# Two transformer layers on eight cores: weights laid out by partition, modulation blocks moved, gate rows by DMA

## The chip, the cores and the metric

The kernel runs on the eight cores of one Trainium2 chip, one batch element on each core, with no exchange between cores. The metric is the device time in microseconds of the slowest core for one execution.

## What is computed

Two layers, each a token mixer and a gated ConvFFN on 2048 latent tokens and 256 context tokens of width 1024. A conditioning vector gives, by one matrix `w_ada` (1024 x 6144) in each layer, six modulation vectors for the latent tokens and six for the context tokens: shift, scale and gate of either half of the layer.

```python
mod = silu(c) @ w_ada[l] + b_ada[l]
sh1, sc1, gt1, sh2, sc2, gt2 = split(mod, 6)       # the same for ctx, from c_ctx
h = rms_norm(x, g_pre_mix[l]) * (1 + sc1) + sh1
y = token_mixer(h, hc, w_in[l], ...)               # h @ w_in, window attention, conv, short conv, @ w_out
x = x + gt1 * rms_norm(y, g_post_mix[l])
h = rms_norm(x, g_pre_ffn[l]) * (1 + sc2) + sh2
x = x + gt2 * rms_norm(conv_ffn(h, w_up[l], w_ffn_dw[l], w_down[l]), g_post_ffn[l])
# ctx goes through the same with its own modulation, in the first layer alone
```

## The kernel before

Weights and x lie in DRAM as f32. Weights are loaded by POOL's DMA queue, which converts them to bf16; x, the scratch of the residual stream (`xs_scratch`) and small vectors go by SP's queue. A function `stage_order` writes out one list of steps for the whole program; each engine walks this list in order and does its own part of each step, with semaphore waits on the events it needs. So a step that waits holds up everything behind it on that engine. `merged` takes a step from each of several generators in turn, `balanced` in proportion to given weights.

The stages of a layer, in order:

- `ada`: the modulation. The 6144 columns come in blocks of 512 columns in layer 0 (12 blocks of 1 MB as written) and of 256 in layer 1 (24 of 512 KB), in two buffers (`WADA`). A block's columns are made with matmuls of the block as weights and two vectors (c and c_ctx) as the moving side. The first third (`ada_part` 0, 32 columns of `MODC`) gives shift and scale of the mixer half, the rest (`ada_part` 1) the ffn half and the gate gains `GCS`. POOL issues the load of block n+1 at the step of block n, after the matmuls of block n-1. Layer 0's blocks are merged with `premix`; layer 1's lie in layer 0's `ffn_up`.
- `premix`: x tiles of 128 tokens are loaded into three buffers (`XT`), squared and summed on ScalarE, scaled (rsqrt on POOL, product on VectorE), transposed by PE in groups of four tiles, and evicted with scale and shift into `HT`.
- `grows`: the gate rows. The gate must lie along the free dimension, the same on all partitions (`GB`, 128 x 2 x 1024). For each of 16 pieces VectorE multiplies the identity by a column of `GCS` (`DIAGF`, one buffer), PE multiplies it by ones in f32, and ScalarE copies four of them at a time from PSUM into `GB`. This is done for the mixer half (ahead of the projection) and for the ffn half (ahead of the down-projection), in both layers.
- `setup`: POOL loads the rotary tables and clears three buffers, VectorE builds 62 diagonals for the convolution.
- `proj`: eight column blocks of `w_in` (`BLOCKS`) in two buffers (`WIN`), over five groups of token columns: q and k with a rotary product (`rot`), then conformer, short convolution and v.
- `mixer`, then `ffn_up` in two halves (22 column pairs j, weights `WUP` in three buffers, a depthwise conv on VectorE, and the product `gt` on POOL) and `ffn_down`, whose steps `post` multiply by `GB`.

The weights in DRAM are the matrices row by row: a load of a block reads, for each of 128 partitions and each of 8 row groups k, one run of the block's width.

Of the kernel before, what the change touches and what calls it, by code (L numbers as in the profile page):

```python
# [12 lines left out]
D = 1024  # L13
# [136 lines left out]
def stage_order():  # L150
# [32 lines left out]
    def ada(l):  # L183
        bw = 512 if l == 0 else 256
        cpb = bw // 128
        step("ada_head", l=l)
        for blk in range(6 * D // bw):
            f_free = take("ps", 0 if l == 0 else 6, "modc", l, 1) if blk == 0 else None
            step("ada_blk", l=l, blk=blk, bw=bw, f=0 if l == 0 else 6, f_free=f_free, n=6 * D // bw, part=16 // cpb)
            yield  # L190
            if blk == 16 // cpb - 1:
                step("ada_part", l=l, part=0, f=0 if l == 0 else 6, blk=blk)
                yield
        step("ada_part", l=l, part=1, f=0 if l == 0 else 6, blk=6 * D // bw - 1)
        yield

    def grows(w, l):
        for r in range(2):
            for k in range(8):
                f = 1 + k // 4  # L200
                f_free = take("ps", f, "gb", w, l, r, k // 4) if k % 4 == 0 else None
                step("grow", sub=w, l=l, r=r, k=k, f=f, f_free=f_free, d_free=take("diagf", 0, "grow_mm", w, l, r, k),
                     gb_free=post_of.get("post"))
# [26 lines left out]
    def proj(l):  # L230
# [12 lines left out]
        load(0)  # L243
        for bi, (kind, idx, ch0, nch) in enumerate(BLOCKS):
            if bi + 1 < len(BLOCKS):
                load(bi + 1)
            buf = bi % 2
            n = None
            if kind == "v":
                for i in range(NT):  # L250
                    n = next_pj()
                    f, f_free = f6("v_hi", l, i)
                    step("v", l=l, bi=bi, i=i, n=n, f=f, f_free=f_free, buf=buf)
            elif kind == "qk":
                pend = None
                for ci in range(nch):
                    c = idx + ci
                    for g, (c0, N) in enumerate(COLTILES):
# [5 lines left out]
                        if g == 4:  # L264
                            step("qk", f_free=f_free, tb=None, **it)
                            continue
# [5 lines left out]
                        pend = it  # L272
                if pend is not None:
                    rot(pend)
            else:
                for g, (c0, N) in enumerate(COLTILES):
# [6 lines left out]
                    for e in ends:  # L283
# [5 lines left out]
                         t1=t1, t1_free=take("tmp", t1, *(("uc", l, idx, g) if kind == "conf" else ("pp", l, idx, g))))  # L289
            take("win", buf, "pj", n)  # L290
# [144 lines left out]

    for l in range(DEPTH):
# [24 lines left out]
def emit(known):  # L461
# [8 lines left out]
    d_wada = [dram("wada%d" % l, [D, 6 * D]) for l in range(DEPTH)]  # L470
    d_vec = [dram("vec%d" % l, [128, NV]) for l in range(DEPTH)]
    d_win = [dram("win%d" % l, [D, NCW * 128]) for l in range(DEPTH)]
    d_sink = [dram("sink%d" % l, [128, 8]) for l in range(DEPTH)]
    d_wout = [dram("wout%d" % l, [D, D]) for l in range(DEPTH)]
    d_wup = [dram("wup%d" % l, [D, 2 * DFF]) for l in range(DEPTH)]
    d_wdn = [dram("wdn%d" % l, [DFF, D]) for l in range(DEPTH)]
    d_out = dram("out", [SEQ, D], kind="ExternalOutput")
    d_xs = dram("xs_scratch", [NTOK, D], kind="Internal")

    st = contextlib.ExitStack()  # L480
    with st:
# [13 lines left out]
        IDENTF = sb("IDENTF", [128, 128], F32)  # L495
# [11 lines left out]
        DIAGF = sb("DIAGF", [128, 128], F32)  # L507
# [74 lines left out]
        def pe_program(pe):  # L582
# [9 lines left out]
            def ada_blk(l, blk, bw, f, f_free, part, **_):  # L592
                if blk == 0:
                    w.wait_ge(*after("ccb"))
                    free(f_free)
                if blk == part:
                    w.wait_ge(*after("modc", l, 0))
# [7 lines left out]

            def grow(w_, l, r, k, f, f_free):
                free(f_free)
                w.wait_ge(*after("const"))
                w.wait_ge(*after("diagf", w_, l, r, k))
                mm(psf[f][:, (k % 4) * 128:(k % 4 + 1) * 128], ONESF[:], DIAGF[:], True, True).then_inc(  # L610
                    *mark("grow_mm", w_, l, r, k))
# [123 lines left out]
            def down(l, half, t, hf, yb, y, f_free):  # L735
# [4 lines left out]
                for k in range(NFF):  # L740
# [3 lines left out]
            through({"ada_blk": ada_blk, "grow": lambda sub, l, r, k, f, f_free, **_: grow(sub, l, r, k, f, f_free),  # L744
                     "tr": tr, "qk": qk, "conf": conf, "short": conf, "v": v, "rot": rot, "conv": conv, "mean": mean,
                     "var": var, "gsq": gsq, "att": att, "wout_mm": wout_mm, "up": up, "down": down})

        def act_program(act):
# [28 lines left out]

            def grow(w_, l, r, k, f, gb_free):
                if k % 4 == 3:
                    free(gb_free)  # L780
                    w.wait_ge(*after("grow_mm", w_, l, r, k))
                    run(GB[:, r, (k // 4) * 512:(k // 4 + 1) * 512], psf[f][:, :], AF.Copy).then_inc(*mark("gb", w_, l, r, k // 4))
# [123 lines left out]
            def gt(l, half, p, ub, width, ns, **_):  # L906
# [4 lines left out]
            through({"ada_head": ada_head, "grow": lambda sub, l, r, k, f, gb_free, **_: grow(sub, l, r, k, f, gb_free),  # L911
                     "norm": norm, "tr": tr, "qk": qk, "conf": conf, "short": short, "v": v, "cvb": cvb, "cen": cen,
# [39 lines left out]

# [443 lines left out]
```

## Time and profile before

| | us |
|---|---|
| median of 3 runs | 2868.08 |
| lowest and highest of them | 2861.06, 2972.26 |
| profiled execution, its own time | 2858.27 |
| its span on the slowest core (first to last instruction) | 2856.4 |
| spans of the eight cores | 2837.4 to 2856.4 |
| PE busy | 2038.3 (71%) |
| ACT, DVE, POOL busy | 1154.6, 1123.2, 648.1 |

All rows below are from that one execution, on the slowest core. Times are from the first instruction; the profiled execution's own time is 1.9 us longer than its span. Names in rows: PE is TensorE, DVE VectorE, ACT ScalarE, POOL GpSimd; L590 is the helper that issues every matmul, L618 the transposes, L763 every ScalarE activation. `BIG` is one large buffer out of which most tiles are cut (WIN, WADA of layer 0, WUP and others), `XN` holds layer 1's WADA.

### The profile page before, as it was taken

Reading aid. Unit: us, or ns where it says so; the run is one execution under the profiler, and the core shown is the slowest. Engines: PE = TensorE matmul, PEld = TensorE weight load, DVE = VectorE, ACT = ScalarE, POOL = GpSimd, SP = SyncE. Lnnn points to the kernel's source line nnn. Section 1 sums busy time; section 2 is a strip of 40 time slices with the busy share of each in tenths; the row PEclk is TensorE's granted clock in tenths of the full one; section 3 lists DMA queues with packets and bytes.
Section 4 is the critical chain, followed back from the end, with each engine's and each line's share of the span. In section 5 each row is a group of like instructions: output and inputs, shape, how many; then the busy total and the mean of one; then the engine's idle time right before and its main releaser. Section 6 shows DMA issues by size and latency. Waiting matters only on the chain.

```text
span 2856.4 us, 34638 instructions; the slowest of 8 cores (2837.4 to 2856.4 us)
## 1 busy us (share of the span) xinstructions
PE 2038.3 (71%) x10683; PEld 994.4 (35%) x10794; DVE 1123.2 (39%) x2197; ACT 1154.6 (40%) x2179; POOL 648.1 (23%) x570
## 2 busy tenths in 40 slices
PE   0259756656646668686999759666666578987998
PEld 0134422222313344333554324322222245543543
DVE  0153232223133555412993153222223257831971
ACT  1422354545554333222552322354645545521541
POOL 1132001020212333122442232001020233422432
PEclk9999877776877888797999869877776899989999
DMA  9623201010115878323552323201010276515652
GB/s 169 144 39 41 34 1 45 15 59 1 59 45 87 137 89 108 49 68 87 64 69 53 99 49 41 34 1 51 9 59 1 64 126 107 67 30 126 75 67 96
DMA packets 177603, 183.09 MB, mean 64 GB/s; under 512 B 9616, under 2 KB 149264, under 8 KB 177168
## 3 DMA queue, kind: packets, MB, share of 16 engines
q0 software_dynamic: 153952, 97.66, 25.9%
q1 hardware_dynamic: 23472, 83.21, 9.2%
q8 instruction: 92, 1.51, 0.2%
q14 instruction: 87, 0.71, 0.1%
HBM read 242.85 MB, written 35.65 MB: 97 GB/s over the span
## 4 chain that ended last, share of the span: by engine, by line
PE 53%; DVE 12%; ACT 11%; issue 10%; DMA 9%; POOL 4%; DVEq 0%; ACTq 0%; POOLq 0%; SPq 0%; another core or an unknown queue 0%
PE psf L590 51%; DVE BIG L932 5%; ACT BIG L763 4%; DMA BIG<-wada 3%; DMA XN<-wada 3%; ACT TMP L763 2%; POOL XT L1191 2%; DMA BIG<-wup 2%; ACT JUNK L763 2%; DVE TMP L932 2%; ACT HT L763 1%; DVE XN L928 1%; POOL STAT L1121 1%; ACT TMPB L763 1%; PE psf L618 1%
## 5 line engine op out<-in xcount | busy, mean ns | idle before, releaser
L590 PE MATMUL psf<-BIG 128*128 128x512 bf16 (+7 forms) x3514 | 866.6, 396 | 191.4 <-DVE TMP L932 60.3
L590 PE MATMUL psf<-HT,BIG 128*128 128x386 bf16 (+5 forms) x4937 | 933.8, 350 | 54.0 <-DMA BIG<-wup 46.3
L932 DVE SCALAR_TENSOR_TENSOR BIG<-psf,VEC,BIG 128x384 f32<-128x384 f32 (+3 forms) x968 | 587.8, 626 | 221.1 <-ACT BIG L763 178.8
L590 PEld LDWEIGHTS psf<-HT,BIG 128*128 128x128 bf16 x4960 | 494.5, 100 | 473.7 <-issue 103.9
L590 PEld LDWEIGHTS psf<-BIG 128*128 128x128 bf16 (+1 forms) x3590 | 349.3, 104 | 657.6 <-issue 392.4
L763 ACT ACTIVATE BIG<-psf,VEC 128x384 f32<-128x384 f32 (+2 forms) x484 | 284.9, 590 | 440.9 <-PE psf L590 434.4
L1121 POOL TENSOR_TENSOR STAT<-STAT,NHALF 128x1 f32<-128x1 f32 x138 | 76.0, 550 | 1247.5 <-DVE STAT L929 1247.3
L763 ACT ACTIVATE BIG<-psf 128x256 bf16<-128x256 f32 (+4 forms) x556 | 213.6, 431 | 294.6 <-PE psf L590 284.4
L1223 POOL TENSOR_TENSOR BIG<-BIG 128x1152 bf16<-128x1152 bf16 (+1 forms) x88 | 197.1, 2239 | 526.1 <-DVE BIG L932 436.8
L618 PE MATMUL psf<-IDENT,XN 128*128 128x128 bf16 x560 | 77.0, 276 | 196.0 <-DVE XN L928 164.6
L763 ACT ACTIVATE JUNK<-XT 128x1024 bf16<-128x1024 f32 x70 | 73.9, 1056 | 278.1 <-POOL XT L1191 217.2
L1191 POOL TENSOR_TENSOR XT<-XT,TMP 128x512 f32<-128x512 f32 x136 | 169.2, 1265 | 73.6 <-DVE TMP L932 70.8
L763 ACT ACTIVATE JUNK<-psf 128x512 bf16<-128x512 f32 x136 | 81.3, 598 | 254.6 <-PE psf L590 251.2
L590 PE MATMUL psf<-TMPB,ONESB 128*128 128x512 bf16 (+1 forms) x96 | 45.8, 509 | 175.9 <-ACT TMPB L763 160.2
L924 DVE TENSOR_TENSOR STAT<-STAT 128x1 f32<-128x1 f32 x68 | 13.6, 199 | 364.9 <-ACT JUNK L763 364.9
L763 ACT ACTIVATE HT<-psf,AB 128x512 bf16<-128x512 bf16 (+1 forms) x152 | 106.7, 742 | 105.9 <-PE psf L618 105.6
L763 ACT ACTIVATE BIG<-BIG 64x512 f32<-64x512 f32 (+3 forms) x160 | 140.4, 877 | 6.6
L618 PEld LDWEIGHTS psf<-IDENT,XN 128*128 128x128 bf16 x560 | 48.4, 119 | 227.1 <-issue 224.0
L932 DVE SCALAR_TENSOR_TENSOR TMP<-psf,STAT,GB 128x512 f32<-128x512 f32 x136 | 95.8, 746 | 65.7 <-POOL STAT L1121 65.7
L924 DVE TENSOR_TENSOR BIG<-psf,BIG 64x512 bf16<-64x512 f32 (+1 forms) x72 | 47.4, 658 | 176.4 <-ACT BIG L763 175.9
L929 DVE TENSOR_SCALAR STAT<-STAT 128x1 f32<-128x1 f32 x138 | 21.0, 153 | 213.7 <-ACT JUNK L763 206.1
L928 DVE TENSOR_SCALAR XN<-XT,STAT 128x1024 bf16<-128x1024 f32 x70 | 73.0, 1043 | 76.8 <-POOL STAT L1121 76.8
(74 smaller groups left out, 1122.1 us busy)
## 6 DMA issues: line engine op xcount, KB each, us to landing
BIG<-wup POOLq DMA_DIRECT2D x88, 512.0 KB, 7.1
XT<-xs_scratch SPq DMA_DIRECT2D x54, 512.0 KB, 4.9
xs_scratch<-XT SPq DMA_DIRECT2D x52, 512.0 KB, 3.0
XT<-x SPq DMA_DIRECT2D x32, 512.0 KB, 4.4
BIG<-wada POOLq DMA_DIRECT2D x12, 1024.0 KB, 14.2
XN<-wada POOLq DMA_DIRECT2D x24, 512.0 KB, 9.2
BIG<-wdn POOLq DMA_DIRECT2D x4, 2816.0 KB, 28.2
out<-XT SPq DMA_DIRECT2D x16, 512.0 KB, 3.7
```

What stands on the lines that cost most here:

```text
L590: return pe.matmul(out, lhsT, rhs, start=start, stop=stop, skip_group_check=True)
L618: i = pe.transpose(psb[f][:, t * 128:(t + 1) * 128], XN[:, t, k * 128:(k + 1) * 128], IDENT[:])
L763: return act.activation(out=out, in_=in_, func=func, **kw)
L924: return dve.tensor_tensor(out=out, in0=in0, in1=in1, op=op)
L928: return dve.tensor_scalar(out=out, in0=in0, scalar1=s1, scalar2=None, op0=op0)
L929: return dve.tensor_scalar(out=out, in0=in0, scalar1=s1, scalar2=s2, op0=op0, op1=op1)
L932: return dve.scalar_tensor_tensor(out=out, in0=in0, scalar=s, in1=in1, op0=op0, op1=op1)
L1121: return pool.tensor_tensor(out=out, in0=in_, in1=NHALF[:, 0:1], op=ALU.pow)
L1191: pool.tensor_tensor(out=x, in0=x, in1=TMP[t1[hf]][:, :], op=ALU.add).then_inc(*mark("res", u, hf))
L1223: pool.tensor_tensor(out=GT[:, j, 0:width], in0=CROW[ub][:, 0:width], in1=CROW[ub + 1][:, 0:width], op=ALU.mult).then_inc(*mark("gt", l, h ...
```

## The change

It has three parts.

1. Every weight matrix is rearranged on the host so that what one load brings to one partition is contiguous in DRAM (`by_partition`): a run of 16 KB for a layer 0 modulation block and 8 KB for a layer 1 block and an up-projection block, where a load read eight runs of 2 KB or 1 KB for each partition.
2. In layer 0, the first four modulation blocks and `ada_part` 0 stand alone at the front; the other eight and `ada_part` 1 are dealt out within `proj`, which now yields after each of its steps, and their sums go to PSUM bank 7. The first two `win` loads are issued ahead of `premix` in both layers.
3. `grows` is gone. SP stores the gate gains of a layer to a DRAM scratch (`gates`, in pieces of 4 bytes), and reads two rows of it back, broadcast to all partitions, into `GB`: for the mixer half behind `proj`, for the ffn half behind the mixer, each after the last `post` that used `GB`.

```diff
     for l in range(DEPTH):
...
+        rest_of_ada = None
         if l == 0:
-            mg = ada(0)
+            rest_of_ada = ada(0)
             for _ in range(5):
-                next(mg)
-            merged([mg, premix(0, [0, 1, 2, 3, 4])])
+                next(rest_of_ada)
+            early_win(l)
+            merged([premix(0, [0, 1, 2, 3, 4])])
         else:
+            early_win(l)
             merged([premix(l, [2])])
-        grows(0, l)
         step("setup", l=l)
-        proj(l)
+        if l == 0:
+            balanced([(proj(l), 50), (rest_of_ada, 12)])
+        else:
+            merged([proj(l)])
+        gates(0, l)
         step("wout_ld", l=l, w_free=[freed.get(("win", b)) for b in range(2)])
...
         balanced([(rest, 30), (itertools.islice(up0, 21), 21)])
+        gates(1, l)
         balanced([(ada(l + 1) if l + 1 < DEPTH else None, 26), (up0, 45)])
-        grows(1, l)
         ffn_down(l, 0)
...
             def ada_ld(l, blk, bw):
...
-                wv = d_wada[l].rearrange("(k p) n -> p k n", p=128)
-                pool.dma_start(out=WADA[l][blk % 2], in_=wv[:, :, blk * bw:(blk + 1) * bw]).then_inc(
+                wv = d_wada[l][:, blk * 8 * bw:(blk + 1) * 8 * bw].rearrange("p (k n) -> p k n", n=bw)
+                pool.dma_start(out=WADA[l][blk % 2], in_=wv).then_inc(
                     *landed("wada%d" % (blk % 2), l, blk))
...
+            def gates(sub, l, gb_free):
+                if sub == 0:
+                    w.wait_ge(*after("gc", l))
+                    sp.dma_start(out=d_g[l].rearrange("a (k p) -> p a k", p=128),
+                                 in_=GCS[l % 2][:].rearrange("p (a k) -> p a k", k=8),
+                                 allow_slow_non_contiguous=True).then_inc(*landed("gates", l))
+                    w.wait_ge(*after("gates", l))
+                if gb_free is not None:
+                    w.wait_ge(*after(*gb_free))
+                rows = d_g[l][2 * sub:2 * sub + 2, :].rearrange("a n -> (a n)")
+                sp.dma_start(out=GB[:].rearrange("p a n -> p (a n)"), in_=rows.partition_broadcast(128)).then_inc(*landed("gb", l, sub))
...
+def by_partition(w, cuts):
+
+    v = np.asarray(w).reshape(-1, 128, w.shape[1])
+    parts = [v[:, :, a:b].transpose(1, 0, 2).reshape(128, -1) for a, b in zip(cuts[:-1], cuts[1:])]
+    return np.ascontiguousarray(np.concatenate(parts, 1))
```

The loads of `win`, `wout`, `wup` and `wdn` change in the same way as that of `wada`, with the layouts to match.

## Rows read from the trace of the kernel before

**Rows 1.** The page: the chain by line, and the DMA engines' busy tenths in 40 slices.
```profile
PE psf L590 51%; DVE BIG L932 5%; ACT BIG L763 4%; DMA BIG<-wada 3%; DMA XN<-wada 3%; ACT TMP L763 2%; POOL XT L1191 2%; DMA BIG<-wup 2%; ACT JUNK L763 2%; DVE TMP L932 2%; ACT HT L763 1%; DVE XN L928 1%; POOL STAT L1121 1%; ACT TMPB L763 1%; PE psf L618 1%
...
DMA  9623201010115878323552323201010276515652
```
**Rows 2.** Timeline of layer 0's front: start, us, engine, line, what [idle before it, releaser].
```profile
41.03 0.19 DVE L924 TENSOR_TENSOR MODC<-psf,VEC 128x32 f32<-128x32 f32 x1 [41.03 <-PE psf L590]
...
52.96 1.06 ACT L763 ACTIVATE JUNK<-XT 128x1024 bf16<-128x1024 f32 x1 [38.94 <-DMA XT<-x]
...
126.97 0.71 PE L618 MATMUL psf<-IDENT,XN 128*128 128x128 bf16 x5 [3.54 <-DVE XN L928]
...
143.95 0.71 PE L618 MATMUL psf<-IDENT,XN 128*128 128x128 bf16 x5 [3.88 <-DVE XN L928]
...
154.29 10.88 DVE L928 TENSOR_SCALAR XN<-XT,STAT 128x1024 bf16<-128x1024 f32 x1 [0.80 <-POOL STAT L1121]
...
154.72 4.06 POOL L1160 MEMSET BIG<- 128x4728 bf16 x1
...
188.90 10.16 DVE L928 TENSOR_SCALAR BIG<-IDENT,VEC 128x128 bf16<-128x128 bf16 x62
...
190.04 4.90 PE L590 MATMUL psf<-HT,BIG 128*128 128x512 bf16 x15 [0.22 <-issue]
```
**Rows 3.** Timeline of layer 1's front: first gate-row matmul and first projection matmul.
```profile
1671.32 0.74 PE L590 MATMUL psf<-DIAGF,ONESF 128*128 128x128 f32 x2
...
1691.93 4.88 PE L590 MATMUL psf<-HT,BIG 128*128 128x512 bf16 x15 [0.22 <-issue]
```
**Rows 4.** Timeline ahead of three down-projections: POOL's last product, PE's first matmul.
```profile
1185.29 2.36 POOL L1223 TENSOR_TENSOR BIG<-BIG 128x1152 bf16<-128x1152 bf16 x1 [5.58 <-DVE BIG L932]
...
1209.18 3.19 PE L590 MATMUL psf<-BIG 128*128 128x512 bf16 x7 [0.22 <-issue]
...
1526.56 4.04 PE L590 MATMUL psf<-BIG 128*128 128x512 bf16 x9 [5.82 <-POOL BIG L1223]
...
2514.03 2.36 POOL L1223 TENSOR_TENSOR BIG<-BIG 128x1152 bf16<-128x1152 bf16 x1 [5.55 <-DVE BIG L932]
...
2535.92 4.44 PE L590 MATMUL psf<-BIG 128*128 128x512 bf16 x15 [0.22 <-issue]
```
**Rows 5.** Layer 1's modulation: PE's waits (total, times, longest), then the timeline.
```profile
PE psf L590 <- DMA XN<-wada: 57.6, 11, 14.1
...
982.31 1.81 POOL L1140 DMA_DIRECT2D XN<-wada  x2
...
1021.21 6.40 PE L590 MATMUL psf<-HT,BIG 128*128 128x385 bf16 x24
...
1174.89 8.08 PE L590 MATMUL psf<-HT,BIG 128*128 128x385 bf16 x48
```
**Rows 6.** Windows: length, busy of PE, PEld, DVE, ACT, POOL, granted clock, DMA share, GB/s.
```profile
20.00:40.00 20.00, 2.66 (x90) 2.49 (x88) 0.00 (x0) 0.00 (x0) 2.62 (x3) 1.00 1.13 153
155.00:164.00 9.00, 0.00 (x0) 0.00 (x0) 9.00 (x1) 0.00 (x0) 9.00 (x3) 1.00 0.61 117
165.00:174.00 9.00, 5.52 (x23) 3.05 (x23) 1.53 (x5) 4.08 (x8) 1.51 (x2) 1.00 0.89 110
```
**Rows 7.** Timeline of VectorE: its first use of the gate rows in layer 0.
```profile
468.90 1.41 DVE L932 SCALAR_TENSOR_TENSOR TMP<-psf,STAT,GB 128x512 f32<-128x512 f32 x2 [0.88 <-POOL STAT L1121]
```
**Rows 8.** Timeline: a modulation block on PE; a q/k step on PE and its rotary add on POOL.
```profile
86.58 1.03 PE L590 MATMUL psf<-CCB,BIG 128*128 128x2 bf16 x32
...
205.86 1.89 PE L590 MATMUL psf<-HT,BIG 128*128 128x512 bf16 x8
...
207.57 1.27 POOL L1175 TENSOR_TENSOR BIG<-TMP 128x512 bf16<-128x512 f32 x1 [0.68 <-DVE TMP L924]
```
**Rows 9.** DMA issues: count, KB as written, median us from issue to landing.
```profile
BIG<-rope POOLq DMA_DIRECT2D x2, 1024.0 KB, 8.8
```
**Rows 10.** Timeline of PE: the first up-projection matmul of layer 0's second half.
```profile
1344.49 5.78 PE L590 MATMUL psf<-HT,BIG 128*128 128x450 bf16 x15 [14.14 <-DMA BIG<-wup]
```

More of the change, by code:

```diff
@@ L184, in ada, with gates @@
         bw = 512 if l == 0 else 256
-        cpb = bw // 128
+        part = 16 // (bw // 128)
+        f = 0 if l == 0 else 6
         step("ada_head", l=l)
         for blk in range(6 * D // bw):
-            f_free = take("ps", 0 if l == 0 else 6, "modc", l, 1) if blk == 0 else None
-            step("ada_blk", l=l, blk=blk, bw=bw, f=0 if l == 0 else 6, f_free=f_free, n=6 * D // bw, part=16 // cpb)
+            f_free = None
+            if blk == 0:
+                f_free = take("ps", f, "modc", l, 0)
+            if blk == part:
+                f = 7 if l == 0 else 6
+                f_free = take("ps", f, "modc", l, 1)
+            step("ada_blk", l=l, blk=blk, bw=bw, f=f, f_free=f_free, n=6 * D // bw)
             yield
-            if blk == 16 // cpb - 1:
-                step("ada_part", l=l, part=0, f=0 if l == 0 else 6, blk=blk)
+            if blk == part - 1:
+                step("ada_part", l=l, part=0, f=f, blk=blk)
                 yield
-        step("ada_part", l=l, part=1, f=0 if l == 0 else 6, blk=6 * D // bw - 1)
+        step("ada_part", l=l, part=1, f=f, blk=6 * D // bw - 1)
         yield
[L197 to L203, printed above, removed]
+    def gates(w, l):
+        step("gates", sub=w, l=l, gb_free=post_of.get("post"))
     def norm_tile(u, t, gid):
@@ L469, in emit @@
     d_perm = dram("perm", [128, 128])
[L470 removed]
+    d_wada = [dram("wada%d" % l, [128, 48 * D]) for l in range(DEPTH)]
     d_vec = [dram("vec%d" % l, [128, NV]) for l in range(DEPTH)]
[L472 removed]
+    d_win = [dram("win%d" % l, [128, 8 * NCW * 128]) for l in range(DEPTH)]
     d_sink = [dram("sink%d" % l, [128, 8]) for l in range(DEPTH)]
[L474 to L476 removed]
+    d_wout = [dram("wout%d" % l, [128, 8 * D]) for l in range(DEPTH)]
+    d_wup = [dram("wup%d" % l, [128, 16 * DFF]) for l in range(DEPTH)]
+    d_wdn = [dram("wdn%d" % l, [128, NFF * D]) for l in range(DEPTH)]
     d_out = dram("out", [SEQ, D], kind="ExternalOutput")
     d_xs = dram("xs_scratch", [NTOK, D], kind="Internal")
+    d_g = [dram("gates%d" % l, [4, D], kind="Internal") for l in range(DEPTH)]
     st = contextlib.ExitStack()
@@ L590, in mm, with ada_blk @@
                 return pe.matmul(out, lhsT, rhs, start=start, stop=stop, skip_group_check=True)
[L592 to L597, printed above, removed]
+            def ada_blk(l, blk, bw, f, f_free, **_):
+                w.wait_ge(*after("ccb"))
+                free(f_free)
                 w.wait_ge(*after("wada%d" % (blk % 2), l, blk))
@@ L742, in down @@
                 i.then_inc(*mark(*y))
-            through({"ada_blk": ada_blk, "grow": lambda sub, l, r, k, f, f_free, **_: grow(sub, l, r, k, f, f_free),
-                     "tr": tr, "qk": qk, "conf": conf, "short": conf, "v": v, "rot": rot, "conv": conv, "mean": mean,
+            through({"ada_blk": ada_blk, "tr": tr, "qk": qk, "conf": conf, "short": conf, "v": v, "rot": rot, "conv": conv, "mean": mean,
                      "var": var, "gsq": gsq, "att": att, "wout_mm": wout_mm, "up": up, "down": down})
@@ L910, in act_program @@
             w.wait_ge(*after("const"))
-            through({"ada_head": ada_head, "grow": lambda sub, l, r, k, f, gb_free, **_: grow(sub, l, r, k, f, gb_free),
-                     "norm": norm, "tr": tr, "qk": qk, "conf": conf, "short": short, "v": v, "cvb": cvb, "cen": cen,
+            through({"ada_head": ada_head, "norm": norm, "tr": tr, "qk": qk, "conf": conf, "short": short, "v": v, "cvb": cvb, "cen": cen,
                      "rs": rs, "swish": swish, "gsq": gsq, "grs": grs, "att": att, "att_out": att_out, "post": post,
@@ L1180, in wout_ld @@
                     free(e)
-                pool.dma_start(out=WOUT[:, :, :], in_=d_wout[l].rearrange("(k p) n -> p k n", p=128)).then_inc(*landed("wout", l))
+                pool.dma_start(out=WOUT[:, :, :], in_=d_wout[l].rearrange("p (k n) -> p k n", n=D)).then_inc(*landed("wout", l))
             def post(u, t1, **_):
```

66 lines of the change are left out of this document (26 added, 40 removed).

## The prediction

> **What bounds the kernel now.** I read the page's chain by line first, then its slices, then the timeline of the stretches that stand out. Half of the chain is TensorE's matmuls, which the change leaves as they are; what it can win lies in the small entries: DMA of wada (3% and 3%) and of wup (2%), and pieces of VectorE and ScalarE [rows 1]. The slices say where the DMA engines are busiest: the first two of 40 (71 us each), with 9 and 6 tenths, and again slices 13 to 16, with 5 to 8 [rows 1].
>
> **The front of layer 0** [rows 2]. The first 32 modulation columns are added at 41.03: four of the twelve wada blocks have to land before any scale exists. From then on POOL's queue alternates a wada load, which waits for the matmuls of two blocks before, with the power op that each tile's norm needs; the fourth x tile's square starts at 52.96. Once the blocks are through, the groups of four tiles run freely: the last transposes of two of them start at 126.97 and 143.95, 17.0 us a group, a chain of square, norm, x load and eviction. The last context tile's norm takes 10.88 us at 154.29, since POOL's memsets (4.06 us and two more) run beside it. Then come the gate rows, sixteen rounds of VectorE building a diagonal and PE multiplying it, with one DIAGF buffer, and the first projection matmul at 190.04.
>
> **The same gate rows elsewhere.** In layer 1 they stand between 1671.32 and 1691.93 [rows 3]: 20.6 us, so layer 0's transposes end near 190.04 − 20.6 = 169.4. Ahead of the down-projections, POOL's last product ends at 1185.29 + 2.36 = 1187.7 and the first matmul comes at 1209.18; in layer 1 it is 2514.03 + 2.36 against 2535.92. Ahead of a second half's down-projection there are no gate rows, and the matmul follows that product directly (5.82 us of idle, released by it) [rows 4].
>
> **Layer 1's modulation** lies in layer 0's up-projection, from 982.31 to 1174.89 + 8.08 = 1183, 201 us. PE waits 57.6 of them for wada, in 11 waits; after a wait 24 matmuls take 6.40 us, where 48 take 8.08 without one [rows 5].
>
> **The change, part by part,** against the profiled run's 2858.27 us (span 2856.4).
>
> *1. Gate rows leave the engines, at four places.* Layer 1's start: −20.6. The ops that build the convolution's diagonals (10.16 us of VectorE from 188.90 [rows 2]) move ahead with it, from under the first projection groups, whose rotary products wait for VectorE, to under the last transposes; I take 2 for that: −22. Down-projections: 1209.18 − 1188.2 = −21 and 2535.92 − 2516.9 = −19. Layer 0's is inside part 2. Added on SP's queue: per layer a store of 16 KB in 4096 pieces of 4 bytes, and two broadcast reads of 1 MB. No row shows such pieces. They are 256 per engine; the win loads moved a 512-byte piece in some 66 ns of an engine (110 GB/s at 0.89 over 16) [rows 6], so about 17 us, at three times that 50. The cover: in layer 0 the gains exist after step 34 of the projection's 49, and VectorE first reads GB at 468.90 [rows 7], after the whole projection, the convolution and a tile of attention. SP's wait has only the tail's x loads behind it, needed as late. For the down-projections the read is issued after the mixer's last tile, ahead of the wada waits at 1021 [rows 5], over 180 us early. So I cost it at 0; it would cost time only above 100 us.
>
> *2. Four blocks instead of twelve ahead of layer 0's projection.* From 20 to 40 us only wada moved, 153 GB/s as written with the engines full (share 1.13) [rows 6]. At 175 (part 4) four blocks, 4.2 MB, take 24 us instead of 27, and their issue is shorter: scales at 36.5 instead of 41 (bounds 32 and 41). From there the fourth x tile needs 11.9 us today, sharing the engines with wada; it will share them with block 5 and two win loads, I take 10, and 3 to its transposes: 49.5. Three groups at 17.0 give 100.5; from there to the last transpose 169.4 − 143.95 = 25.5 as today, the memsets included: projection from 126 instead of 190.04, **−64** (−56 to −72). The win loads are on POOL ahead of the norms and cost them two issues.
>
> *3. Eight blocks inside the projection.* PE now shows them: 32 matmuls in 1.03 us [rows 8], 8.2 in all, which DMA waits hid until now. The code deals them out after steps 1, 5, 9, 13, 17, 21, 26 and 30 of 49. A q/k step is eight matmuls in 1.89 us and a rotary one, so four and a block bring PE back after some 8.7. Block n+1 is loaded from block n's place in POOL's queue, behind a rotary add that ends 3 us after PE passed (207.57 + 1.27 against 205.86) [rows 8], and lands 8.8 us later if it behaves like rope, the same size in 16 KB runs [rows 9]: 11.8 against 8.7. A block that waits 3.1 gives the next load that much of a start, so every second one waits: two or three of 3.1, and slower matmuls behind each, some 9 us. Less 2 for the diagonals: **+15** (+6 to +35). In the conv and short steps PE comes back later and nothing waits.
>
> *4. Contiguous weights in the up-projections.* As written, rows of 1 KB (win) moved at 110/0.89 = 124 GB/s of full engines, runs of 16 KB (rope) at 117/0.61 = 192 [rows 6]; the new runs are 8 KB, I take 175, nearer rope. The Trainium skill ("DMA: Bandwidth & Descriptors", Specifications) says that 512 B are enough for line rate; by that rule this part would be nothing, and the two windows speak against it. A 512 KB load shrinks from 4.1 to 2.9 us of the engines; those that PE waits for have about one more ahead of them: 2.2 each, some 22 for eleven, and 8 for the slow restarts (2.4 each) of waits that vanish: **−30** (−10 to −60). The first wup load of a half (14.14 us of PE idle [rows 10], four such starts): 2 each, **−8** (0 to −14).
>
> The sum: −22 −21 −19 −64 +15 −30 −8 = −149, so 2709 for an execution like the profiled one. The median of the runs shown lies 10 us above that execution, the lowest 3; I add 5: **2714**.
>
> **Rivals.**
> *A. Contiguous runs give nothing:* the bytes are the limit, not the pieces. Then part 4 is −2 instead of −38, the scales come at 41 and the projection waits 4 more: −104, 2759. For it: 153 GB/s as written is 306 read. Against: rope's 0.61. 20%.
> *B. The wada waits vanish altogether,* when a load fits behind one up step. 15 products of 8.1 and 24 blocks of 0.4 make 131 us of the 201; −65 instead of −30: 2679. 20%.
> *C. The projection starves,* a wait in place of those removed: loads beside win take twice rope's time, 3 + 17.6 against 8.7, on average 6 for six blocks, and six slow restarts: +54 instead of +15, 2753. 10%.
> *D. Slower: the new layout loads badly.* Today the 128 partitions of a row read neighbouring addresses; afterwards each has a stream of its own, 32 to 192 KB from the next. If that halved the 124 to 62 GB/s, the 20.4 MB of the modulation stretch (24 blocks, 15 wup loads) would take 329 us instead of 201, +128 in place of −30, and the front and the loads in the projection some 100 more: about 2970. It turns slower than before below some 78. Against it: rope's partitions lie 16 KB apart, and it is the fastest load here. The Trainium skill (same page, "Latency and other measured facts") tells of such halving at a pitch of 4 MiB and of next to none at 512 KiB; by it this case would not come. 3%.
> My forecast: 47%.
>
> **How the numbers follow.** The favourable bounds added up come to 2661, the unfavourable to 2770; A, B and C lie inside, so **2662 to 2770** leaves out D and the corner. A change of 2% (57 us) is about what a measurement of this kernel can tell from none. All cases but D end under 2811: faster 0.95, within 2% 0.03, slower 0.02.
>
> **What would show it.** The projection's first matmul near 126 in layer 0 and no f32 matmul left; down-projections within 1 us of POOL's last product; eight groups of 128x2 matmuls in the projection, with waits under 4 us; GB landed long before VectorE asks; wada waits in the up-projection near 30 in sum. I am wrong if loads take as long to land as now (A), or if the projection waits over 20 us for wada (C).

## The result, and the profile after

The changed kernel takes 2764 to 2769 us where the kernel before took 2861 to 2868 beside it: **ratio 0.9658, interval 0.9623 to 0.9693**. That is 98 us off by the ratio and 94 in the two profiled executions, where 149 were forecast; 2714 was predicted, and 2768 lies just under the top of the range, 2770. Some executions here, of every kernel, were up to 7% longer with the cores of one die at a lower clock; times and ratios in this text are of the others. The profiled execution took 2763.93 us (span 2762.4, core 4; before 2856.4).

The starts of TensorE's stages in the two timelines cut the span into ten stretches. The first two lines of this table say where the 94 us came from; the others (e1 to e11) belong to the experiments below.

| kernel | front | projection | mixer | modulation | to down | down, half 1 | layer-1 start | layer-1 proj, mixer | layer-1 half 0 | end | span |
|---|---|---|---|---|---|---|---|---|---|---|---|
| before | 190.0 | 133.3 | 668.3 | 183.3 | 34.2 | 317.4 | 165.4 | 595.2 | 349.5 | 219.7 | 2856.4 |
| after | 129.7 | 159.4 | 664.9 | 169.2 | 13.0 | 316.8 | 156.7 | 593.8 | 338.6 | 220.3 | 2762.4 |
| e1 | 183.4 | 135.9 | 660.5 | 167.9 | 33.7 | 316.7 | 164.7 | 595.9 | 358.6 | 220.9 | 2838.2 |
| e2 | 189.1 | 136.0 | 671.7 | 182.1 | 13.4 | 318.0 | 163.4 | 597.0 | 332.2 | 219.9 | 2822.9 |
| e3 | 132.4 | 164.7 | 672.0 | 182.4 | 13.0 | 317.2 | 159.1 | 595.3 | 331.9 | 219.8 | 2787.8 |
| e4 | 128.3 | 176.8 | 663.7 | 168.6 | 33.7 | 316.0 | 164.7 | 595.8 | 360.0 | 221.4 | 2829.0 |
| e5 | 130.9 | 149.7 | 665.5 | 166.3 | 13.9 | 316.8 | 145.4 | 596.5 | 340.2 | 220.1 | 2745.3 |
| e6 | 129.0 | 156.3 | 666.2 | 170.5 | 13.0 | 316.9 | 167.9 | 594.0 | 340.9 | 220.3 | 2775.1 |
| e7 | 128.8 | 159.4 | 666.8 | 167.1 | 13.4 | 317.7 | 155.7 | 591.4 | 331.8 | 221.2 | 2753.3 |
| e8 | 129.3 | 152.2 | 665.9 | 169.5 | 13.9 | 316.2 | 145.7 | 597.0 | 328.0 | 221.2 | 2739.0 |
| e9 | 129.3 | 142.1 | 664.9 | 138.0 | 13.8 | 317.1 | 146.7 | 597.5 | 331.7 | 221.6 | 2702.7 |
| e10 | 129.4 | 140.1 | 667.2 | 139.4 | 13.9 | 298.1 | 146.1 | 597.8 | 316.9 | 223.2 | 2672.1 |
| e11 | 132.4 | 145.1 | 672.0 | 153.1 | 15.9 | 300.5 | 145.5 | 597.9 | 317.5 | 221.8 | 2701.6 |

"Front" ends at the first projection matmul, "projection" at the first convolution matmul, "mixer" at the first block of layer 1's modulation, "modulation" at the end of its last. "To down" ends at the first down-projection matmul, "layer-1 start" runs from the second half's down-projection to layer 1's first projection matmul, and "layer-1 half 0" from its first up-projection to that of half 1.

The chain by line and the DMA slices of after (compare [rows 1]). TensorE's share fell; VectorE's and the x loads' (`XT<-xs_scratch`) entries are new or larger.

```profile
PE psf L604 45%; DVE BIG L928 11%; ACT BIG L766 4%; ACT TMP L766 3%; POOL XT L1175 2%; DMA XN<-wada 2%; ACT JUNK L766 2%; DMA BIG<-wada 2%; DMA XT<-xs_scratch 2%; DVE TMP L928 2%; DMA BIG<-wup 2%; ACT HT L766 1%; DVE XN L924 1%; POOL STAT L1105 1%; ACT TMPB L766 1%
...
DMA  8467101010115666223332452101010264324433
```

Layer 0's front and projection in the timeline of after (start, us, engine, line, what [idle before it, releaser]); it answers to [rows 2]. The scales come no earlier than before, the projection starts 60 us earlier, and inside it stand three waits for wada and one, the longest, for win.

```profile
41.09 0.19 DVE L920 TENSOR_TENSOR MODC<-psf,VEC 128x32 f32<-128x32 f32 x1 [41.09 <-PE psf L604]
...
129.69 3.57 PE L604 MATMUL psf<-HT,BIG 128*128 128x512 bf16 x8
...
151.95 0.94 PE L604 MATMUL psf<-CCB,BIG 128*128 128x2 bf16 x32 [2.58 <-DMA BIG<-wada]
163.14 0.94 PE L604 MATMUL psf<-CCB,BIG 128*128 128x2 bf16 x32 [3.52 <-DMA BIG<-wada]
182.99 0.94 PE L604 MATMUL psf<-CCB,BIG 128*128 128x2 bf16 x32 [2.89 <-DMA BIG<-wada]
255.51 25.75 PE L604 MATMUL psf<-HT,BIG 128*128 128x512 bf16 x120 [6.77 <-DMA BIG<-win]
```

That win load (768 KB) was issued at 225.94, and 0.2 us later SyncE issued the store of the gate columns. The chain of after, and then the windows of after (DMA share and GB/s are the last two columns), show what met: 29.4 us for the load, the DMA engines at 0.90 of their time, and 25 GB/s moved.

```profile
225.94 29.43 DMA BIG<-win
```

```profile
225.00:245.00 20.00, 20.00 (x96) 9.22 (x95) 3.39 (x14) 3.64 (x7) 0.53 (x1) 1.00 0.90 25
...
20.00:40.00 20.00, 2.98 (x97) 2.84 (x98) 0.00 (x0) 0.00 (x0) 3.37 (x5) 1.00 1.01 157
...
950.00:1120.00 170.00, 132.55 (x1024) 76.95 (x1025) 100.41 (x167) 61.74 (x95) 49.61 (x49) 0.87 0.65 115
```

The second window answers to [rows 6]: 157 GB/s where 153 were, with the engines full in both. The third is layer 1's modulation; the waits of after there sum to 42.5 us, in as many pieces as before [rows 5]:

```profile
PE psf L604 <- DMA XN<-wada: 42.5, 11, 9.7
```

At the start of layer 1 (compare [rows 3]) the DMA issues of core 4 from 1530 to 1620 us (KB each, median us to landing) show the store again, and x loads of 11.8 us and win loads of 30.5 beside it:

```profile
XT<-xs_scratch SPq DMA_DIRECT2D x6, 512.0 KB, 11.8
BIG<-win POOLq DMA_DIRECT2D x2, 512.0 KB, 30.5
...
gates<-GC SPq DMA_DIRECT2D x1, 16.0 KB, 37.3
```

The premix of layer 1 waits for those x loads. The down-projection of layer 0 (compare [rows 4]) starts 0.4 us behind the end of GpSimd's last product (1133.48 + 2.36), within the 1 us forecast; the 5.03 us in its row are TensorE's idle time before it. The first up-projection of half 1 waits for wup as long as before [rows 10]:

```profile
1583.72 1.06 ACT L766 ACTIVATE JUNK<-XT 128x1024 bf16<-128x1024 f32 x1 [9.69 <-DMA XT<-xs_scratch]
1588.93 1.06 ACT L766 ACTIVATE JUNK<-XT 128x1024 bf16<-128x1024 f32 x1 [4.06 <-DMA XT<-xs_scratch]
...
1133.48 2.36 POOL L1207 TENSOR_TENSOR BIG<-BIG 128x1152 bf16<-128x1152 bf16 x1 [5.95 <-DVE BIG L928]
1136.19 4.42 PE L604 MATMUL psf<-BIG 128*128 128x512 bf16 x10 [5.03 <-POOL BIG L1207]
...
1271.54 2.03 PE L604 MATMUL psf<-HT,BIG 128*128 128x450 bf16 x5 [13.98 <-DMA BIG<-wup]
```

One more new wait stands in layer 1's half 0. GpSimd's residual add waits for an x load issued together with the second half of w_down:

```profile
2257.45 0.54 POOL L1198 DMA_DIRECT2D BIG<-wdn  x1
2275.74 2.48 POOL L1175 TENSOR_TENSOR XT<-XT,TMP 128x512 f32<-128x512 f32 x2 [8.65 <-DMA XT<-xs_scratch]
```

### The profile page after: what moved, and what is told of

It is laid out like the page before. It is cut to its first block, busy times and chain, and to the rows that moved or that the text cites. A ratio compares the mean times of both kernels' runs of the same rounds, so it can differ in the third digit from the quotient of the medians.

```text
span 2762.4 us, 34255 instructions; the slowest of 8 cores (2737.2 to 2762.4 us)
## 1 busy us (share of the span) xinstructions
PE 2015.9 (73%) x10666; PEld 964.8 (35%) x10666; DVE 1103.9 (40%) x2133; ACT 1144.4 (41%) x2163; POOL 599.4 (22%) x568
## 4 chain that ended last, share of the span: by engine, by line
PE 46%; DVE 17%; ACT 11%; issue 10%; DMA 10%; POOL 4%; DVEq 0%; ACTq 0%; POOLq 0%; SPq 0%
PE psf L604 45%; DVE BIG L928 11%; ACT BIG L766 4%; ACT TMP L766 3%; POOL XT L1175 2%; DMA XN<-wada 2%; ACT JUNK L766 2%; DMA BIG<-wada 2%; DMA XT<-xs_scratch 2%; DVE TMP L928 2%; DMA BIG<-wup 2%; ACT HT L766 1%; DVE XN L924 1%; POOL STAT L1105 1%; ACT TMPB L766 1%
## 5 line engine op out<-in xcount | busy, mean ns | idle before, releaser
L604 PE MATMUL psf<-BIG 128*128 128x512 bf16 (+6 forms) x3590 | 884.3, 399 | 161.6 <-DVE TMP L928 59.6
L928 DVE SCALAR_TENSOR_TENSOR BIG<-BIG,VEC,TMP 128x512 bf16<-128x512 bf16 (+1 forms) x72 | 47.9, 717 | 121.0 <-ACT TMP L766 120.9
## 6 DMA issues: line engine op xcount, KB each, us to landing
BIG<-wdn POOLq DMA_DIRECT2D x4, 2816.0 KB, 22.8
```

What stands on the lines that cost most here:

```text
L604: return pe.matmul(out, lhsT, rhs, start=start, stop=stop, skip_group_check=True)
L928: return dve.scalar_tensor_tensor(out=out, in0=in0, scalar=s, in1=in1, op0=op0, op1=op1)
```

## The experiments

The theory after reading the two traces: the store in 4-byte pieces is not free, since it holds the DMA engines while win and x loads are under way; a contiguous w_down delays an x load; and contiguity shortens fewer waits than its transfer rate promised. The rival: the early win loads, or the contiguous layout as a whole, crowd the x loads, and the store is a bystander.

### One part alone, and one part taken back

**e1**, the kernel before with the new layouts of all five weights and nothing else; the other loads change in the manner of this one:

```diff
-                wv = d_wada[l].rearrange("(k p) n -> p k n", p=128)
-                pool.dma_start(out=WADA[l][blk % 2], in_=wv[:, :, blk * bw:(blk + 1) * bw])...
+                wv = d_wada[l][:, blk * 8 * bw:(blk + 1) * 8 * bw].rearrange("p (k n) -> p k n", n=bw)
+                pool.dma_start(out=WADA[l][blk % 2], in_=wv)...
```

> The kernel before with the weights laid out contiguous per partition and nothing else. Theory 1 (contiguity shortens the layer-1 modulation stage alone, where the waits for wada fell from 57.6 to 42.5 us, and nothing at the front, where the scales stood at 41.03 before and 41.09 after): 15 us off, 2849 us beside 2864 for before, ratio 0.995. Theory 2 (the large contiguous runs also slow SyncE's x loads, which landed in 14.9 us instead of 4.8 at the layer-1 start): no gain, 2864 us or up to 15 more. The prediction on record had 38 us off: 2826.

Measured: 2839 to 2844 us, ratio 0.9929 [0.9897, 0.9961]: 20 us off. The table gives front −6.6, mixer −7.8 (the first w_up loads lie in its last steps, and TensorE's waits for them fell from 11.7 to 7.7 us; what gives the rest was not tested), modulation −15.5, and layer 1's half 0 **+9.1**: GpSimd there waits 13.1 us for x beside w_down (timeline of e1).

```profile
2335.84 2.48 POOL L1196 TENSOR_TENSOR XT<-XT,TMP 128x512 f32<-128x512 f32 x2 [13.13 <-DMA XT<-xs_scratch]
```

So contiguity gives something, against rival A, and takes some back, against the forecast.

**e2**, the kernel before with the gate rows by DMA and nothing else:

```diff
-        grows(0, l)
         step("setup", l=l)
-        proj(l)
+        merged([proj(l)])
+        gates(0, l)
...
+        gates(1, l)
         balanced([(ada(l + 1) if l + 1 < DEPTH else None, 26), (up0, 45)])
-        grows(1, l)
```

> The kernel before with the gate rows by store and broadcast read and nothing else. The prediction on record, where the two transfers are free, has 62 us off by the three places (22, 21, 19): 2802 us beside 2864. Theory 1 (the store in 4096 pieces of 4 bytes holds the DMA engines for about 40 us in each layer): 13 us of it are given back at the layer-1 start, where the premix waits for x, and up to 7 in layer 0's projection: 2815 to 2822 us, ratio 0.983 to 0.985.

Measured: 2824 us, ratio 0.9882 [0.982, 0.9945], 34 us off: less than either theory said. "To down" fell by 20.8 and layer 1's half 0 by 17.3, as forecast. The start of layer 1 fell by 2.0 only, though the gate rows' 20.6 us are gone from it: the last square of its premix comes 6.8 us later behind the down-projection's start (133.9 against 127.1), and then TensorE waits for win, whose load is issued behind the premix and which the gate rows had covered (timeline of e2):

```profile
189.14 5.88 PE L594 MATMUL psf<-HT,BIG 128*128 128x512 bf16 x15 [16.02 <-DMA BIG<-win]
...
1673.79 5.95 PE L594 MATMUL psf<-HT,BIG 128*128 128x512 bf16 x15 [11.67 <-DMA BIG<-win]
```

Layer 0 shows the same, at a place that the 62 us did not count: its gate rows are gone too, and the front fell by 0.9 us only, since the first projection matmul waits 16.0 us for win (first line).

**e3**, the changed kernel with the old layouts (e1's diff backwards).

> The changed kernel with the old row-wise layout of all five weights. Theory 1 (contiguity is worth 15 us in the layer-1 modulation stage and a few us of wada waits in layer 0's projection): 2783 to 2793 us beside 2768 for the changed kernel, ratio to before 0.972 to 0.975. Theory 2 (the large runs cost the x loads what they gain elsewhere): 2768 us, 0.966, or below, with x loads at the layer-1 start back near 4.8 us.

Measured: 2785 to 2789 us, with one run of 2820 that widens the interval to 0.9786 [0.9667, 0.9905]; some 20 us slower than the changed kernel by three of the four times. Theory 2 falls: beside the front (+2.7) the stretches that get longer are again projection, mixer and modulation (+5.3, +7.2, +13.2), and layer 1's half 0 gets shorter by 6.7. At the layer-1 start a square still waits 14.8 us for x: the layout isn't what slows those.

**e4**, the changed kernel with the gate rows on the engines again:

```diff
+        if l > 0:
+            gates(0, l)              # grows of before: VectorE, TensorE, ScalarE
         step("setup", l=l)
...
+        if l == 0:
+            gates(0, l)
...
         balanced([(ada(l + 1) if l + 1 < DEPTH else None, 26), (up0, 45)])
+        gates(1, l)
```

> The changed kernel with the gate rows made on TensorE, VectorE and ScalarE again (layer 0's first set behind the projection, where the gate columns are first there; layer 1's first set ahead of the diagonals, as before). If the two transfers are free, their removal gives nothing back and the engines' work costs 22 + 21 + 19 us and some 20 more behind layer 0's projection: 2850 us beside 2768. Theory 1 (the 4-byte store costs 6.8 us of win wait and about 13 us at the layer-1 start): 20 us less, about 2830 us; and the win load issued beside wada in the projection then lands in under 15 us instead of 29.4, and the layer-1 x loads in 5 to 8 us instead of 14.9.

Measured: 2826 to 2831 us, ratio 0.9893 [0.9858, 0.9928], 60 us more than the changed kernel by the times and 67 by the ratios; theory 1 said some 2830. The win load that took 29.4 us lands in 6.9, the wait for win shrinks from 6.8 to 2.0 us, and the premix's last square stands 126.9 us behind the down-projection's start, as in the kernel before (127.1; changed kernel 139.0). The early win loads are still there, so they don't delay the x loads.

### The store, the early win loads, and w_down

**e5**: the same store in pieces of 512 bytes. TensorE turns the 128x32 gate columns by one f32 matmul against the identity, ScalarE copies the result out of PSUM.

```diff
+                mm(psf[f][0:32, 0:128], GCS[l % 2][:, 0:32], IDENTF[:], True, True).then_inc(*mark("gtr", l))
...
-                    sp.dma_start(out=d_g[l].rearrange("a (k p) -> p a k", p=128),
-                                 in_=GCS[l % 2][:].rearrange("p (a k) -> p a k", k=8),
-                                 allow_slow_non_contiguous=True)...
+                    sp.dma_start(out=d_g[l].rearrange("a (k p) -> (a k) p", p=128), in_=GROW[0:32, :])...
```

> The changed kernel with the gate columns turned by one TensorE matmul against an identity and one ScalarE copy, and the 16 KB stored in 32 pieces of 512 bytes in place of 4096 of 4; the store of both layers is issued at about the same points as in the changed kernel. Theory 1 (the 4-byte pieces hold the DMA engines): the store lands in under 4 us, the win load that took 29.4 us in under 12, the wait of 6.8 us for win goes, the last square of the layer-1 premix stands 127 us behind the start of the down-projection as in the kernel before, not 139: 18 us off, 2748 to 2752 us beside 2768. Theory 2 (it is the early win loads and wada that crowd the x and win loads, not the store): 2766 to 2770 us.

Measured: 2746 to 2749 us, ratio 0.9600 [0.9585, 0.9615], at the lower edge of theory 1's range: **the piece size of a 16 KB store is worth 17 us by the ratios, 20 by the times**. The projection lost 9.7 us and the layer-1 start 11.3. DMA issues of e5, first the whole run, then core 4 from 1530 to 1620 us as above for the changed kernel:

```profile
BIG<-win POOLq DMA_DIRECT2D x4, 768.0 KB, 6.4
...
gates<-GROW SPq DMA_DIRECT2D x2, 16.0 KB, 3.2
```

```profile
XT<-xs_scratch SPq DMA_DIRECT2D x6, 512.0 KB, 5.5
...
BIG<-win POOLq DMA_DIRECT2D x2, 512.0 KB, 9.8
...
gates<-GROW SPq DMA_DIRECT2D x1, 16.0 KB, 5.1
```

The two stores landed in 1.4 and 5.1 us (40.7 and 37.3 in the changed kernel) with the same bytes, and the x and win loads beside the second in 5.5 and 9.8 us instead of 11.8 and 30.5. In layer 0 this store goes out some 35 us later than in the changed kernel (260.70 against 226.14), since TensorE turns the columns only then, so there its place changed too; in layer 1 it comes at the same point, right behind the premix's last x load.

**e6**: layer 1's first two win loads behind the premix again, the 4-byte store kept.

```diff
         else:
-            early_win(l)
             merged([premix(l, [2])])
         step("setup", l=l)
+        if l > 0:
+            early_win(l)
```

> The changed kernel with layer 1's two first win loads issued behind the premix and rope, as in the kernel before; the store in 4-byte pieces stays. Theory 1 (the store alone slows the x loads): the last square of the layer-1 premix still stands 133 us or more behind the start of the down-projection (127 in the kernel before, 139 in the changed one), total 2764 to 2770. Theory 2 (early win): 127 us, and 12 us off: 2756.

Measured: 2769 to 2777 us, ratio 0.9690 [0.9671, 0.9710], 9 us slower than the changed kernel by the ratios, where theory 1 said about the same and theory 2 faster. The premix's last square stands 138.8 us behind the down-projection's start, so the store alone delays it: the rival falls. And without the early issue win is next, as in e2. The two waits of e6, on ScalarE and TensorE:

```profile
1589.56 1.06 ACT L767 ACTIVATE JUNK<-XT 128x1024 bf16<-128x1024 f32 x1 [15.75 <-DMA XT<-xs_scratch]
```

```profile
1619.82 5.81 PE L605 MATMUL psf<-HT,BIG 128*128 128x512 bf16 x16 [11.26 <-DMA BIG<-win]
```

**e7**: w_down alone in the old layout.

```diff
-                    wdv = d_wdn[l].rearrange("p (k n) -> p k n", n=D)
+                    wdv = d_wdn[l].rearrange("(k p) n -> p k n", p=128)
```

> The changed kernel with w_down alone in the old row-wise layout (4 KB runs in place of 44 KB). Theory 1 (the contiguous w_down load delays an x load beside it, on which the residual add and the output projection of layer 1 wait 8.65 us): that wait goes, the stretch from the first up-projection of layer 1 to its half 1 takes 332 us in place of 338.6, and the total is 2760 to 2763. Theory 2 (the stretch is longer for another weight or by chance): 2766 to 2772, as contiguity gives w_down nothing else.

Measured: four runs 2754 to 2761 us, one 2782, ratio 0.9656 [0.9619, 0.9693]: in the times alone no difference from the changed kernel can be told. The trace shows what changed: the x load issued with w_down's second half lands in 9.4 us instead of 18.1, the add behind it no longer waits for x, and layer 1's half 0 takes 331.8 us instead of 338.6 (timeline of e7).

```profile
2253.53 1.08 POOL L1198 DMA_DIRECT2D BIG<-wdn  x1
2264.25 2.49 POOL L1175 TENSOR_TENSOR XT<-XT,TMP 128x512 f32<-128x512 f32 x2 [1.06 <-DVE TMP L928]
```

**e8**: both repairs, e5 and e7.

> Both together: the store in 32 pieces of 512 bytes and w_down row-wise. If the two mechanisms are separate, their gains add: 2741 to 2745 us, ratio to before 0.957 to 0.959. If they are one (the DMA engines busy with either), no better than the larger of the two.

Measured: 2737 to 2742 us, ratio 0.9575 [0.9559, 0.9591]; 7 us less than e5 by the ratios (the intervals overlap a little), and layer 1's half 0 at 328.0 against 340.2. Against e7 the projection and the layer-1 start fell by 7.2 and 10.0, the store's share again. The gains add.

### Why contiguity gave so little in the modulation stretch

As written, the stretch moved 106 GB/s at a DMA share of 0.84 (126 per full engines), and the changed kernel 115 at 0.65 (177): the rate that the forecast took, 175, is there. The window of before, to be held against the third one of after above:

```profile
985.00:1170.00 185.00, 134.09 (x1021) 77.17 (x1022) 100.72 (x167) 61.81 (x95) 60.73 (x48) 0.85 0.84 106
```

TensorE's waits fell by a quarter only (57.6 to 42.5), though the engines now stand idle a third of the time; e9 and e10 test how far the waits are a matter of the time of issue.

**e9**, on e8: GpSimd issues block n+2 right behind the matmuls of block n, not at block n+1's place in its queue, behind another w_up pair's products.

```diff
-                if blk + 1 < n:
+                first = 4 if l == 0 else 0
+                if blk <= first and blk + 1 < n:
                     ada_ld(l, blk + 1, bw)
+                if blk >= first and blk + 2 < n:
+                    ada_ld(l, blk + 2, bw)
```

> The kernel of the two repairs (32-piece store, w_down row-wise; 2741 us) with each wada load of the layer-1 stage, and of layer 0's blocks from the sixth on, issued one block earlier: right behind the matmuls that free its buffer, no longer at the next block's place in GpSimd's queue. Theory 1 (contiguity gained 14 us there and not 30 because PE waits for the distance from issue to landing, with the DMA engines at a share of only 0.65, and not for their rate): the waits for wada in the layer-1 stage fall from about 42 to under 20 us and those in the projection from 8 to under 4; 25 us off, 2712 to 2722. Theory 2 (the rate of the transfers is the limit): the waits stay within 5 us of 42, total 2735 to 2743.

Measured: 2704 to 2712 us, ratio 0.9476 [0.9451, 0.9500], 28 us less than e8 by the ratios, a little more than theory 1 said. The modulation stretch took 138.0 us instead of 169.5, its waits 23.1 instead of 43.8, where theory 1 wanted under 20; in the projection the waits for wada are gone, and one of 2.8 us for win has come. Waits for the stage (us in total, times, longest) and window of the stretch, first e8 and then e9:

```profile
PE psf L614 <- DMA XN<-wada: 43.8, 11, 11.9
947.00:1117.00 170.00, 137.02 (x1057) 79.46 (x1058) 102.94 (x171) 63.37 (x98) 48.96 (x47) 0.88 0.63 111
```

```profile
PE psf L614 <- DMA XN<-wada: 23.1, 7, 11.1
936.00:1074.00 138.00, 125.07 (x1054) 75.82 (x1055) 103.25 (x172) 64.23 (x99) 49.50 (x48) 0.96 0.83 137
```

The waits give 20.7 of the 31.5 us. The rest is TensorE's busy time for the same work, 125.1 us instead of 137.0: between fewer waits its granted clock was 0.96 in the mean instead of 0.88.

**e10**, on e9: the first two w_up loads of each second half are issued ahead of the first half's down-projection.

```diff
     def ffn_up(l, half, banks, js):
...
-        step("up_head", l=l, half=half, js=js, wup_free=[freed.get(("wup", b)) for b in range(2)])
+        if half == 0:
+            up_head(l, half, js)
...
+        up_head(l, 1, list(range(NFF)))
         ffn_down(l, 0)
         merged([ffn_up(l, 1, (0, 1, 2, 3), list(range(NFF)))])
```

> As the one before, and besides it the first two w_up loads of each second half are issued ahead of the first half's down-projection and not behind its last residual add in GpSimd's queue. Theory 1 (PE's 14 us of idle at both starts is the landing time of loads issued too late, 200 to 250 GB/s for three at once with the engines full, so that contiguity alone could not shorten it): both waits fall from 13 to 14 us to under 5, 18 to 24 us less than the run before: 2690 to 2700. Theory 2 (something else holds the second half): no change against the run before.

Measured: 2673 to 2676 us, ratio **0.9359 [0.9331, 0.9386]**, 33 us less than e9 by the ratios and more than expected: TensorE goes into either half 1 without a wait, the stretches that end in half 1's first matmul lost 16.2 and 14.7 us, and the first half 1 another 2.8. This is the best kernel, 184 us under the kernel before beside it (2857 to 2859) and some 93 under the changed one.

**e11**, e10 with all five weights row-wise.

> The kernel with all repairs (32-piece store, early wada and w_up loads; 2674 us) with all five weights in the old row-wise layout. Theory 1 (contiguity helps only where a load's landing time is waited for; with the loads issued early most of it is hidden, and what is left is the stretch of layer 1's modulation, where the DMA engines stood at 0.84 of their time row-wise): the layer-1 stage takes 140 to 150 us instead of 139, total 2676 to 2692. Theory 2 (the row-wise loads are limited by the DMA engines' rate, and a lead cannot help them): the layer-1 stage stays above 165 us, total 2698 or more.

Measured: 2698 to 2703 us, ratio 0.9433 [0.9401, 0.9464]: 21 us slower than e10 by the ratios, above what theory 1 allowed, and the stretch took 153.1 us where theory 2 said 165 or more. Both hold in part. Issuing early shortens the stretch by 29 us in the old layout too (182.4 in e3), and what is left of the layout is 13.7. The windows within that stretch, first e10 and then e11, end in granted clock, DMA share and GB/s:

```profile
940.00:1075.00 135.00, 123.97 (x1013) 74.53 (x1012) 101.27 (x169) 62.85 (x97) 48.53 (x46) 0.95 0.78 137
```

```profile
952.00:1100.00 148.00, 125.62 (x1019) 75.01 (x1016) 101.88 (x170) 62.91 (x97) 60.40 (x47) 0.94 1.01 125
```

Row-wise and issued early, the loads keep the DMA engines full, 1.01 for 125 GB/s; contiguous, 0.78 does for 137. So the lead takes what was a matter of issue, and then, row-wise, the engines' rate is the limit, which is theory 2's mechanism. The layouts are worth some 20 us in three settings (e1, e3, e11; in the last of the four weights without w_down, which is row-wise in e10 too).

## Why the prediction was wrong

**Part 1, the gate rows.** The down-projections' steps hold: "to down" fell by 21.2 (−21 forecast), layer 1's by 17.8 (−19) once w_down is row-wise (e7). The start of layer 1 fell by 8.7 where −22 was forecast; with the cheap store it falls by 20.0 (e5), so the step was right and something paid it back. **The first step that failed is "I cost it at 0"**, of the two added transfers. The size was right: 17 to at most 50 us was estimated for the store, and it took 37 to 41 on the profiled core. The cover was wrong: I asked who waits for GB (nobody, at any time) and not who shares the DMA engines. The store cost 9.7 us in the projection, through a win load, and 11.3 in layer 1, through x loads: 21 of the missing 55 (7.2 and 10.0 between e7 and e8, the same repair on another kernel). The Trainium skill ("DMA: Bandwidth & Descriptors", Specifications) says that a transfer under 512 B is read, modified and written; the runs agree that such pieces are dear, 39.0 us against 3.2 (medians of two) for the same 16 KB, and no trace shows the reading.

**Part 2, the front.** −60.3 for −64: the projection starts at 129.7, forecast 126. The scales didn't move to 36.5: from 20 to 40 us full engines moved 157 GB/s, not the 175 I took, and 153 before [rows 6]. Everything behind them came as worked out: the fourth tile's transposes 13.0 us behind the scales (at 54.07), three groups of 16.7 us each, and 25.5 us from there to the projection.

**Part 3, eight blocks in the projection.** The stretch grew by 26.1. Without the store's 9.7 it is +16.4, the forecast +15, and the waits are the three that were worked out (2.6, 3.5 and 2.9 us for "two or three of 3.1"). e9 shows that they too were a matter of when the next load is issued.

**Part 4, contiguous weights, is the second step that failed; it was mis-sized**: −14.1 for −30 in the modulation stretch, where e1 alone has −15.5. At the four starts of the halves −8 was forecast, 2 each; the waits there fell by 0.2 and 0.4 us at the halves 1 (13.98 for 14.14 [rows 10]) and, inside the mixer stretches, by 3.5 and 2.7 at the halves 0. That comes near −8 in sum, but as another kernel with the same layout of w_up (e7) shows nothing of it (43.8 us for 43.2 before), it is not to be told from chance. The price per load was right (177 GB/s of full engines), and what followed from it wasn't: each wait was to shrink by 2.2 us, the engine time of the loads ahead of it, and several were to vanish. All 11 are still there, 1.4 us shorter each. About half of their sum was the time of issue: one block earlier, and they fell from 43.8 to 23.1 us and the stretch by 31 (e9); what the rest waits for was not tested. e10 shows the same of the w_up loads, issued behind GpSimd's last residual add. Not forecast was **+6.8 for w_down**, whose change I had costed at nothing: the layout delays an x load on which GpSimd waits (9.1 in e1, 12.2 between e5 and e8).

The misses add up, each stretch's measured change less its term: 21.0 for the store, 15.9 for part 4 in the modulation stretch, 3.1 for its starts (8.0, less 4.9 that the two mixer stretches gained), 6.8 for w_down, 3.7 at the front, 4.4 in the rest of the projection, layer 1's start and its half 0: 55 in all. The store, part 4's 15.9 and w_down are shown by runs. The front's 3.7 comes of the scales, 4.6 later than forecast, and is there again in each run with this front and contiguous weights (128.3 to 130.9); the remaining 3.1 and 4.4 are within what stretches differ from run to run.

**The rivals.** A (2759) came nearest in number, and not by its mechanism: it was right that the scales stay at 41, but contiguous runs are worth 20 us (e1, e3, e11), not 2. C named the stretch that grew, and the wrong transfer: the projection starves for win, behind the store, and waits 9.0 us for wada. B would have needed the waits to vanish, which e9 half does by another means. D didn't come, and one of its premises was misread: in a block of `w_ada` as written, the runs of neighbouring partitions are not neighbours in DRAM either but lie a row of the matrix apart, 24 KB. The rule of the Trainium skill ("DMA: Bandwidth & Descriptors", Specifications) that 512 B suffice for line rate, by which part 4 would be nothing, is not borne out: 126 against 177 GB/s per full engines.

## What to carry to other kernels

Ask of an added DMA not only who waits for its data but which loads share the engines while it runs, and count its pieces, not its bytes: the same 16 KB were 39 us or 3. Where an engine waits for a load, look at the DMA share in that stretch first: below full, as 0.65 here, moving the issue earlier in its queue is worth more than a faster layout (31 us against 14 here); where the engines are full, as in e11, the layout is what is left. When work leaves the critical path, name the transfer that it had covered; win was next here, and only its earlier issue kept the gain.

## What the runs showed of the hardware that was not expected

**The cores hinder each other in pairs.** In the changed kernel the stores landed in 22 to 24 us (median of two) on cores 0, 3, 5 and 6, and in 38 to 40 on cores 1, 2, 4 and 7: one of each of the pairs 0 and 1, 2 and 3, 4 and 5, 6 and 7. The faster one is the one that stored first, if the cores start together (each core's time runs from its own first instruction). Over the five kernels with the 4-byte store (after, e2, e3, e6, e7) that holds in 36 of 40 cases; in two of the other four the two stores lie over 23 us apart, and two are layer 0 of e3, where all eight cores took 31 to 35 us. DMA issues of core 5 from 1530 to 1620 us, to be held against those of its partner, core 4, above:

```profile
XT<-xs_scratch SPq DMA_DIRECT2D x6, 512.0 KB, 5.9
...
BIG<-win POOLq DMA_DIRECT2D x2, 512.0 KB, 10.3
...
gates<-GC SPq DMA_DIRECT2D x1, 16.0 KB, 19.5
```

Core 5 stored at 1562.94 and its x loads are undisturbed; core 4 stored at 1576.36, its own x and win loads slowed already from 1567 us on (46 GB/s at a share of 1.03 up to 1572, where e5 moved 250 at 1.07 from 1557 to 1562, in the same phase). In layer 0 it is the same: TensorE waits for that win load 6.8, 8.0, 4.9 and 8.5 us on the four slower cores and on none of the others. The slowest core sets the time, so the later of a pair pays for both. In e7 the roles of cores 0 and 1 are exchanged: in layer 0 core 1 stored 4.3 us ahead of core 0, and their medians are 20.0 and 35.0. The Trainium skill ("HBM Reference", Specifications (TRN2)) says that the two cores of a pair share the bandwidth of a memory domain; that would fit, and no run here shows where the two stores meet.

**The contiguous w_down load held up its neighbour.** Contiguous, w_down came in runs of 44 KB per partition instead of 4 KB and landed sooner (22.8 us against 28.2 of before), but the 512 KB x load issued with its second half in layer 1 took 18.1 us in the changed kernel and 22.6 in e1, and 5.2 to 10.4 beside the row-wise one (before, e3, e7, e8). That the run length is the reason was not tested apart from the layout.
